# Scores of the second block's mixer as three products of rounded parts, split by VectorE at the end of each rotation

## The chip, the cores and the metric

One core of a Trainium2 chip runs one program. The metric is the device time of one execution in microseconds, lower is better. TensorE (PE) multiplies, VectorE (DVE) and ScalarE (ACT) work elementwise, GpSimd (POOL) does one kind of operation here, and SyncE (SP) issues most transfers.

## The reference

Two transformer stacks run one after the other on 512 tokens of 1024 channels. The change lies in the mixer of the second one: a differential attention (queries `dq`, keys `dk`) and a sparse attention (queries `nq`; keys `kc` compressed, `ks` selected, `kw` of a window). Cut to what matters:

```python
def apply_rope(x, cos, sin):
    x1, x2 = xf[..., :half], xf[..., half:]
    return jnp.concatenate([x1 * cos - x2 * sin, x2 * cos + x1 * sin], axis=-1)

dq, dk = apply_rope(dq, c4, s4), apply_rope(dk, c4, s4)
nq = apply_rope(nq, c3, s3)
k_cmp = compress(apply_rope(kc_, c3, s3), cmp_pe_k, cmp_k_w1, cmp_k_w2)
k_sel, k_win = apply_rope(ks_, c3, s3), apply_rope(kw_, c3, s3)

s  = jnp.einsum('bqhcd,bkhcd->bhcqk', qb, k) * scale        # differential scores
sc = jnp.einsum('bqghd,bcgd->bqghc', qb, kc) * scale        # compressed
ss = jnp.einsum('bqghd,bqgnld->bqghnl', qb, ksel) * scale   # selected
sw = jnp.einsum('bqghd,bkgd->bqghk', qb, kwb) * scale       # window
```

All is fp32.

## The kernel before

Activations lie transposed, channels on the 128 partitions and tokens along the free dimension. Weights come as slabs of 128 x 1024: SP loads one into `raw` (two buffers), ScalarE rounds it to `w_hi` (fp32r, a shorter fp32 that TensorE multiplies in one pass), GpSimd subtracts, `w_lo = raw - w_hi` (line 517, two halves of 512 columns per slab), and TensorE multiplies three times: high by high, high by low, low by high (lines 542 to 544, `product`). Scores, flips and values of the attentions are plain F32 products.

The second block's mixer is written by hand for each engine in the same frame. `E_PLAN` spreads the projections of the input weights (`q`, `k`, `v`, `nq`, `ks`, ... each 8 products deep) over 96 halves and 6 before them. 48 steps run over them. Steps 0 to 15 are the differential attention: 4 heads p, 4 blocks i of 128 queries, width w = 128 (i + 1). Steps 16 to 47 are the sparse attention: 4 pairs of heads, 4 blocks, two branches (selected, window). In the first group a half holds some 5 products, in the second one or two. I call them the dense and the sparse part.

In step s TensorE runs, in program order: the scores of s (`e_scores`, two heads in the two halves of the array's rows, line 989), the projections of half 2s, the transposes of the probabilities of s - 1 (`e_flip`, L998), half 2s + 1, and the values of s - 1 (`e_values`, L1026 and L1035). Among the projections stand short turns, one of them `cs`: the compressed scores of a pair of heads, four products of `QT` with `kcmp` (L961), at steps 15, 21, 30 and 38.

VectorE's order in step s is: `maxima` of s (L1794), what half 2s has finished, `e_take` of s - 1 (copies the flipped probabilities to `turned`, L2215 and L2217), additions of rotations that ended in half 2s - 1, `e_shares` of s, half 2s + 1, `e_combine` (dense part alone), additions of half 2s.

A rotation goes like this: TensorE's projection ends; VectorE multiplies it out of PSUM by sine and cosine (L2151, L2152); ScalarE swaps the halves of each head through `tmp` (L1471, four pieces); VectorE adds both (L2108, in `e_second`) and raises `rope_ready`. There are 15: q, k and nq four times each, kc, ks and kw. `q` and `nq` go to `QT`, `k` to `KTT` (named KT in the trace), two buffers each; `ks` and `kw` to `k_sel` and `k_win`. VectorE's `link` makes it wait for its own last instruction.

Of the kernel before, what the change touches and what calls it, by code (L numbers as in the profile page):

```python
# [32 lines left out]
F32 = mybir.dt.float32  # L33
F32R = mybir.dt.float32r
I32 = mybir.dt.int32
ALU = mybir.AluOpType
# [3 lines left out]
P = 128  # L40
S = 512
# [4 lines left out]
HEAD = 64  # L46
# [13 lines left out]
CQ = 2 * 32  # L60
# [257 lines left out]
E_ROPE = {}  # L318
# [28 lines left out]
def build(nc, slabs, x_in, params_in, consts_in, pos1_in, pos2_in, rel_in, lam_in, y_out):  # L347
    n_slabs = slabs.shape[0]
    rel_rows = nc.dram_tensor("rel_rows", (8, E_LEN), F32, kind="Internal").ap()
    with ExitStack() as stack:  # L350
        def sb(name, shape, dt=F32, scope=stack):
            return scope.enter_context(nc.sbuf_tensor(name, [P] + list(shape), dt))
# [6 lines left out]
        SC = stack.enter_context(nc.psum_tensor("score_banks", [P, 4, S], F32))  # L359
# [4 lines left out]
        u_hi, u_lo = sb("u_hi", [KT, S], F32R), sb("u_lo", [KT, S], F32R)  # L364
        raw = sb("raw", [2, SLAB])
        w_hi, w_lo = sb("w_hi", [2, SLAB], F32R), sb("w_lo", [2, SLAB], F32R)
        cos1, sin1, cos2, sin2 = (sb(n, [S]) for n in ("cos1", "sin1", "cos2", "sin2"))
        consts, params = sb("consts", [N_CONST]), sb("params", [N_PARAM])
        ident_r, strict_r = sb("ident_r", [P], F32R), sb("strict_r", [P], F32R)
        region = ExitStack()  # L370
        q_t, k_t = sb("q_t", [2, S], F32, region), sb("k_t", [2, S], F32, region)
        region.close()
        region = ExitStack()
        QT, KTT = sb("QT", [2, S], F32, region), sb("KT", [2, S], F32, region)
        QM, KM = sb("QM", [2, S], F32, region), sb("KM", [2, S], F32, region)
        region.close()
        hold = stack.enter_context(nc.sbuf_tensor("region_qk", [P, 8 * S], F32))
        del hold
# [2 lines left out]
        tmp = sb("tmp", [4, S])  # L381
# [9 lines left out]
        region = ExitStack()  # L391
# [5 lines left out]
        region = ExitStack()  # L397
# [4 lines left out]
        inner.close()  # L402
        region.close()
        region = ExitStack()
        k_sel, k_win = sb("k_sel", [S], F32, region), sb("k_win", [S], F32, region)
        V_sel, V_win = sb("V_sel", [NB, P], F32, region), sb("V_win", [NB, P], F32, region)
        kcmp, V_cmp = sb("kcmp", [CQ], F32, region), sb("V_cmp", [P], F32, region)
        o_raw = sb("o_raw", [S], F32, region)
# [4 lines left out]
        left = ExitStack()  # L413
        x2 = sb("x2", [2, S], F32, left)
        left.close()
        left = ExitStack()
# [3 lines left out]
        region = ExitStack()  # L420
# [4 lines left out]
        region = ExitStack()  # L425
        m_hi, m_lo = sb("m_hi", [KT, S], F32R, region), sb("m_lo", [KT, S], F32R, region)
        region.close()
        hold = stack.enter_context(nc.sbuf_tensor("region_m", [P, 2 * KT * S + 4], F32))
        del hold
        region = ExitStack()  # L430
        sq, acc, acc2 = sb("sq", [2, S], F32, region), sb("acc", [S], F32, region), sb("acc2", [S], F32, region)
        region.close()
        region = ExitStack()
        soft = sb("soft", [2, 2, S], F32, region)
        region.close()
        region = ExitStack()
# [3 lines left out]
        hold = stack.enter_context(nc.sbuf_tensor("region_n", [P, 4 * S], F32))  # L440
# [17 lines left out]
        swapped, rope_ready = sem("swapped"), sem("rope_ready")  # L458
# [15 lines left out]
        scored, maxed, weighed = sem("scored"), sem("maxed"), sem("weighed")  # L474
# [53 lines left out]
        def _(pe):  # L528
# [398 lines left out]
            def e_turn(name, p):  # L927
                at = e_banks[name, p]
                if name in TURNED:
                    pe.wait_ge(gemm_free, done[TURNED[name], p])  # L930
                bank = open_ring(at)
                if name in ("vt", "vst", "vwt"):
                    for t in range(NB):
                        last = pe.transpose(bank[:, t * P:(t + 1) * P], VT[:, t * P:(t + 1) * P], ident)
                elif name == "gt":
                    for t in range(NB):
                        last = pe.transpose(bank[:, t * 24:(t + 1) * 24], VT[0:24, t * P:(t + 1) * P], ident[0:24, 0:24])
                elif name == "tk":
                    for t in range(2):
                        last = pe.transpose(bank[:, t * CC:(t + 1) * CC], hs[0:CC, t * P:(t + 1) * P], ident[0:CC, 0:CC])  # L940
                elif name == "w2":
                    pe.wait_ge(hid_ready, p + 1)
                    w2 = PC[("w2_k", "w2_v")[p]].start
                    for t in range(2):
                        cols = params[:, w2 + HEAD * t:w2 + HEAD * (t + 1)]
                        if p == 0:
                            last = pe.matmul(bank[0:HEAD, 0:CC], cols, hidT[:, t, :], start=(t == 0), stop=(t == 1))
                    for g in range(2 * p):
                        for t in range(2):
                            cols = params[:, w2 + HEAD * t:w2 + HEAD * (t + 1)]  # L950
                            last = pe.matmul(bank[0:CMP_BLOCKS, HEAD * g:HEAD * (g + 1)],
                                             hidT[:, t, CMP_BLOCKS * g:CMP_BLOCKS * (g + 1)], cols,
                                             start=(t == 0), stop=(t == 1))
                elif name == "ns":
                    pe.wait_ge(sub_sq, p + 1)
                    last = pe.matmul(bank, ones, sq_e[:, :], start=True, stop=True)
                elif name == "cs":
                    pe.wait_ge(rope_ready, E_ROPE["nq", p])
                    pe.wait_ge(gemm_free, done["w2", 0])
                    for i in range(NB):  # L960
                        last = pe.matmul(bank[:, i * CQ:(i + 1) * CQ], QT[:, p % 2, i * P:(i + 1) * P], kcmp[:, :],  # L961
                                         start=True, stop=True)
                elif name == "pct":
                    pe.wait_ge(pc_ready, p + 1)
                    for i in range(NB):
                        last = pe.transpose(bank[0:CQ, i * P:(i + 1) * P], pc[:, i, :], ident)
                close_ring(last, at, name, p)
# [8 lines left out]
            def e_scores(s):  # L976
                p, i, br, w = e_step(s)
                if s >= 2:
                    pe.wait_ge(taken, E_BASE + s - 1)
                if br == 0:  # L980
                    keys, need = KTT[:, p % 2, :], max(E_ROPE["q", p], E_ROPE["k", p])
                else:
                    keys = (k_sel, k_win)[br - 1][:, :]
                    need = max(E_ROPE["nq", p], E_ROPE[("ks", "kw")[br - 1], 0])
                if i == 0:
                    pe.wait_ge(rope_ready, need)
                for head in range(2):
                    rows = slice(HEAD * head, HEAD * (head + 1))
                    pe.matmul(SC[:, 2 * (s % 2) + head, 0:w], QT[rows, p % 2, i * P:w], keys[rows, 0:w], start=True,  # L989
                              stop=True, skip_group_check=True).then_inc(scored, 1)  # L990

            def e_flip(s):
                p, i, br, w = e_step(s)
# [600 lines left out]
        def _(dve):  # L1594
            c = Counts()

            def link(ins):


                ins.then_inc(dve_step, 1)  # L1600
                c.link.now += 1
                dve.wait_ge(dve_step, c.link.at())
# [496 lines left out]
            def rotated(name, p):  # L2099
                return {"q": QT[:, p % 2, :], "nq": QT[:, p % 2, :], "k": KTT[:, p % 2, :], "ks": k_sel[:, :],  # L2100
                        "kw": k_win[:, :], "kc": sq_e[:, :]}[name]

            def e_second(name, p):
                if name in ROTATED:
                    n = E_ROPE[name, p]
                    dve.wait_ge(swapped, n)
                    dst = rotated(name, p)
                    dve.tensor_tensor(dst, dst, tmp[:, 2 + n % 2, :], ALU.add).then_inc(rope_ready, 1)  # L2108
                elif name == "tk":

                    dve.wait_ge(hid_exp, p + 1)
# [370 lines left out]
```

## Time and profile before

| what | us |
|---|---|
| median of three runs | 2082.27 |
| the runs | 2082.26, 2082.27, 2084.47 |
| the profiled execution's own time | 2084.69 |
| its span, first to last instruction | 2082.9 |
| TensorE busy | 2029.1 |
| VectorE, ScalarE, GpSimd busy | 993.9, 904.2, 865.3 |

A busy time is a sum over the whole span; what ends last in a stage is read from that stage's waits. In a timeline's row the bracket gives how long the engine stood idle ahead of it, and whose instruction released it. Matmuls are pipelined, so their rows overlap: the pace is read from one row's start to the next one's, not from the duration. Line numbers are those of the kernel before.

### The profile page before, as it was taken

The page shows a single profiled execution, that of the slowest core. Times are in us where ns is not written, and L with a number is a line of the kernel's source. Part 1 is how long each engine was busy: PE and PEld are TensorE (multiplying, and loading weights), DVE is VectorE, ACT ScalarE, POOL GpSimd, SP SyncE. Part 2 cuts the span into 40 slices and gives each one's busy share as a digit, 9 for nine tenths or more (in the row PEclk, how much of TensorE's full clock was granted, in tenths as well). Part 3 has the DMA queues.
Part 4 walks back from the last instruction along what each step waited for, and adds up shares of the span by engine and source line. Part 5 has one row for each costly group of instructions (what it writes and reads, how often), then busy time and mean ns, then how long its engine had stood idle before and what let it go on. Part 6 is the DMA issues. An engine that isn't in the chain of part 4 may idle for free.

```text
span 2082.9 us, 28463 instructions
## 1 busy us (share of the span) xinstructions
PE 2029.1 (97%) x9900; PEld 1596.8 (77%) x9900; DVE 993.9 (48%) x1563; ACT 904.2 (43%) x1760; POOL 865.3 (42%) x648
## 2 busy tenths in 40 slices
PE   9999999999999999999999999998989999999997
PEld 6777688888887766688888887776667878888886
DVE  6444555322264678652312265666555563223133
ACT  5444543323343664552323356765553343223234
POOL 3222345444454322244444454542114554545454
PEclk9999999999999999999999999999999999999999
DMA  4222122322222111022223232321102322232323
GB/s 157 65 70 84 58 100 93 101 92 101 91 100 91 64 58 42 31 92 100 96 97 100 91 101 71 112 92 41 42 31 71 101 91 97 95 101 92 101 94 109
DMA packets 50580, 177.87 MB, mean 85 GB/s; under 512 B 5536, under 2 KB 5800, under 8 KB 50480
## 3 DMA queue, kind: packets, MB, share of 16 engines
q1 hardware_dynamic: 48096, 172.07, 24.7%
q10 hardware_dynamic: 2384, 4.43, 0.6%
q8 instruction: 67, 1.10, 0.2%
q14 instruction: 33, 0.27, 0.0%
HBM read 174.36 MB, written 2.12 MB: 85 GB/s over the span
## 4 chain that ended last, share of the span: by engine, by line
issue 46%; PE 31%; POOL 19%; DVE 2%; POOLq 1%; ACT 1%; DVEq 0%; ACTq 0%
POOL w_lo L517 19%; PE gemm_banks L542 9%; PE gemm_banks L544 9%; PE gemm_banks L543 9%; PE score_banks L989 1%; PE out_bank L1035 1%; PE score_banks L998 1%; DVE turned L2217 1%; POOLq L511 0%; ACT tmp L1471 0%; POOLq L516 0%; DVE score_banks L1794 0%; DVE x L2313 0%; PE out_bank L1026 0%; PE gemm_banks L961 0%
## 5 line engine op out<-in xcount | busy, mean ns | idle before, releaser
L517 POOL TENSOR_TENSOR w_lo<-raw,w_hi 128x512 fp32r<-128x512 f32 x644 | 865.1, 1365 | 1200.4 <-ACT w_hi L1106 1200.2
L1106 ACT ACTIVATE w_hi<-raw 128x512 fp32r<-128x512 f32 x644 | 370.8, 623 | 782.5 <-PE gemm_banks L544 777.9
L542 PE MATMUL gemm_banks<-h_hi,w_hi 128*128 128x512 f32 x1512 | 612.8, 405 | 4.6 <-POOL w_lo L517 3.0
L544 PE MATMUL gemm_banks<-h_hi,w_lo 128*128 128x512 f32 x1512 | 590.5, 391 | 0.0
L543 PE MATMUL gemm_banks<-h_lo,w_hi 128*128 128x512 f32 x1512 | 589.8, 390 | 0.0
L542 PEld LDWEIGHTS gemm_banks<-h_hi,w_hi 128*128 128x128 f32 x1512 | 282.8, 187 | 98.2 <-issue 35.4
L542 PE MATMUL gemm_banks<-u_hi,w_hi 128*128 128x512 f32 x864 | 339.3, 393 | 5.6 <-POOL w_lo L517 1.5
L543 PE MATMUL gemm_banks<-u_lo,w_hi 128*128 128x512 f32 x864 | 336.3, 389 | 0.0
L544 PE MATMUL gemm_banks<-u_hi,w_lo 128*128 128x512 f32 x864 | 336.3, 389 | 0.0
L544 PEld LDWEIGHTS gemm_banks<-h_hi,w_lo 128*128 128x128 f32 x1512 | 282.8, 187 | 62.5
L543 PEld LDWEIGHTS gemm_banks<-h_lo,w_hi 128*128 128x128 f32 x1512 | 283.4, 187 | 55.7 <-issue 2.9
L1690 DVE TENSOR_TENSOR x<-gemm_banks,x 128x512 f32<-128x512 f32 x112 | 77.4, 691 | 312.5 <-PE gemm_banks L544 311.4
L542 PEld LDWEIGHTS gemm_banks<-u_hi,w_hi 128*128 128x128 f32 x864 | 162.3, 188 | 43.0 <-issue 2.7
L544 PEld LDWEIGHTS gemm_banks<-u_hi,w_lo 128*128 128x128 f32 x864 | 162.2, 188 | 34.2
L543 PEld LDWEIGHTS gemm_banks<-u_lo,w_hi 128*128 128x128 f32 x864 | 162.3, 188 | 33.6 <-issue 0.5
L1894 DVE TENSOR_TENSOR u_lo<-tmp,u_hi 128x512 fp32r<-128x512 f32 x86 | 108.4, 1261 | 125.6 <-ACT u_hi L1304 108.6
L1208 ACT ACTIVATE probs<-score_banks,top 128x128 f32<-128x128 f32 (+3 forms) x192 | 99.6, 524 | 133.4 <-DVE top L1794 131.5
L1216 ACT ACTIVATE probs<-probs,share 128x128 f32<-128x128 f32 (+3 forms) x160 | 81.1, 554 | 77.8 <-DVE share L1816 36.0
L1618 DVE TENSOR_TENSOR tmp<-gemm_banks,rstd 128x512 f32<-128x512 f32 x52 | 36.0, 692 | 141.0 <-PE gemm_banks L544 139.6
L1886 DVE SCALAR_TENSOR_TENSOR tmp<-gemm_banks,rstd 128x512 f32<-128x512 f32 x64 | 44.3, 692 | 121.0 <-PE gemm_banks L544 118.3
L1637 DVE TENSOR_TENSOR acc<-acc,sq 128x512 f32<-128x512 f32 x51 | 70.8, 1389 | 11.1 <-ACT sq L1124 9.3
L1794 DVE CUSTOM_DVE_ANT_0 score_banks<-score_banks,sin 128x128 f32<-128x128 f32 (+3 forms) x96 | 45.4, 514 | 39.3 <-PE score_banks L989 39.1
(317 smaller groups left out, 1869.0 us busy)
## 6 DMA issues: line engine op xcount, KB each, us to landing
raw<-slabs SPq DMA_DIRECT2D x322, 512.0 KB, 3.3
table<-rel_rows ACTq DMA_DIRECT2D x4, 512.0 KB, 3.5
x<-x_t SPq DMA_DIRECT2D x4, 256.0 KB, 7.0
x<-x_t ACTq DMA_DIRECT2D x4, 256.0 KB, 7.2
cos<-pos SPq DMA_DIRECT2D x2, 256.0 KB, 10.1
y_t<-x SPq DMA_DIRECT2D x2, 256.0 KB, 2.8
y_t<-x ACTq DMA_DIRECT2D x2, 256.0 KB, 2.7
y_t<-x SPq DMA_DIRECT2D x1, 512.0 KB, 2.8
```

Source lines behind the costliest of these rows:

```text
L517: pool.tensor_tensor(w_lo[:, j, part], raw[:, j, part], w_hi[:, j, part].bitcast(F32), ALU.subtract).then_inc(slab_split, 1)
L542: pe.matmul(out, high, rhs_hi, start=first, stop=False)
L543: pe.matmul(out, high, rhs_lo, start=False, stop=False)
L544: return pe.matmul(out, low, rhs_hi, start=False, stop=last)
L1106: act.activation(w_hi[:, m % 2, part], raw[:, m % 2, part], ACT.Copy).then_inc(slab_hi, 1)
L1208: act.activation(probs[:, b, head, 0:w], SC[:, 2 * b + head, 0:w], ACT.Exp, bias=top[:, b, head:head + 1], scale=-1.0, accum_out=mass[:, b ...
L1216: act.activation(probs[:, b, head, 0:w], probs[:, b, head, 0:w], ACT.Copy, scale=share[:, b, head:head + 1]).then_inc(evened, 1)
L1637: dve.tensor_tensor(sums[:, :], sums[:, :], sq[:, c.acc.slot, :], ALU.add).then_inc(acc_ready, 1)
L1690: dve.tensor_tensor(x[:, j, :], bank, x[:, j, :], ALU.add).then_inc(gemm_free, 1)
L1794: last = dve.tensor_tensor_reduce(z, z, masks[head], -1.0, 3e38, ALU.add, ALU.min, top[:, b, head:head + 1])
L1886: dve.scalar_tensor_tensor(tmp[:, s, :], result(), 0.0, rstd[:, :], ALU.max, ALU.mult).then_inc(gemm_free, 1)
L1894: dve.tensor_tensor(u_lo[:, j, :], tmp[:, 2 + s, :], u_hi[:, j, :].bitcast(F32), ALU.subtract).then_inc(act_lo, 1)
```

## The change

At the end of each rotation but that of `kc` VectorE no longer raises `rope_ready` with the addition: it copies the sum to an fp32r tile (high), waits, subtracts it from the sum into a second fp32r tile (low), and raises the semaphore with that. The scores become three products for each head, high queries by high keys, high by low, low by high, that accumulate in PSUM. A step of 128 columns runs over 256 columns of keys. The compressed scores, whose keys stay F32, become two F32 products each, with the high and with the low queries. The low tiles lie where the sums lay, the high ones where tiles of the first block lay (`QM`, `KM`, `cos1`); the high window keys go to `KT_hi`.

```diff
...
@@ -373,6 +382,10 @@
         region = ExitStack()
         QT, KTT = sb("QT", [2, S], F32, region), sb("KT", [2, S], F32, region)
         QM, KM = sb("QM", [2, S], F32, region), sb("KM", [2, S], F32, region)
+        region.close()
+        region = ExitStack()
+        QT_lo, KT_lo = sb("QT_lo", [2, S], F32R, region), sb("KT_lo", [2, S], F32R, region)
+        QT_hi, KT_hi = sb("QT_hi", [2, S], F32R, region), sb("KT_hi", [2, S], F32R, region)
         region.close()
         hold = stack.enter_context(nc.sbuf_tensor("region_qk", [P, 8 * S], F32))
         del hold
...
@@ -958,8 +974,10 @@
                     pe.wait_ge(rope_ready, E_ROPE["nq", p])
                     pe.wait_ge(gemm_free, done["w2", 0])
                     for i in range(NB):
-                        last = pe.matmul(bank[:, i * CQ:(i + 1) * CQ], QT[:, p % 2, i * P:(i + 1) * P], kcmp[:, :],
-                                         start=True, stop=True)
+                        pe.matmul(bank[:, i * CQ:(i + 1) * CQ], QT_hi[:, p % 2, i * P:(i + 1) * P].bitcast(F32),
+                                  kcmp[:, :], start=True, stop=False)
+                        last = pe.matmul(bank[:, i * CQ:(i + 1) * CQ], QT_lo[:, p % 2, i * P:(i + 1) * P].bitcast(F32),
+                                         kcmp[:, :], start=False, stop=True)
                 elif name == "pct":
                     pe.wait_ge(pc_ready, p + 1)
                     for i in range(NB):
@@ -978,16 +996,22 @@
                 if s >= 2:
                     pe.wait_ge(taken, E_BASE + s - 1)
                 if br == 0:
-                    keys, need = KTT[:, p % 2, :], max(E_ROPE["q", p], E_ROPE["k", p])
+                    keys, need = (KT_hi[:, p % 2, :], KT_lo[:, p % 2, :]), max(E_ROPE["q", p], E_ROPE["k", p])
                 else:
-                    keys = (k_sel, k_win)[br - 1][:, :]
+                    keys = ((k_sel_hi[:, :], k_sel_lo[:, :]), (KT_hi[:, 0, :], k_win_lo[:, :]))[br - 1]
                     need = max(E_ROPE["nq", p], E_ROPE[("ks", "kw")[br - 1], 0])
                 if i == 0:
                     pe.wait_ge(rope_ready, need)
-                for head in range(2):
-                    rows = slice(HEAD * head, HEAD * (head + 1))
-                    pe.matmul(SC[:, 2 * (s % 2) + head, 0:w], QT[rows, p % 2, i * P:w], keys[rows, 0:w], start=True,
-                              stop=True, skip_group_check=True).then_inc(scored, 1)
+
+                n = max(w, 2 * P)
+                for queries, part in ((QT_hi, 0), (QT_hi, 1), (QT_lo, 0)):
+                    for head in range(2):
+                        rows = slice(HEAD * head, HEAD * (head + 1))
+                        last = pe.matmul(SC[:, 2 * (s % 2) + head, 0:n], queries[rows, p % 2, i * P:w],
+                                         keys[part][rows, 0:n], start=(queries is QT_hi and part == 0),
+                                         stop=queries is QT_lo, skip_group_check=True)
+                        if queries is QT_lo:
+                            last.then_inc(scored, 1)
 
             def e_flip(s):
                 p, i, br, w = e_step(s)
@@ -2100,12 +2124,24 @@
                 return {"q": QT[:, p % 2, :], "nq": QT[:, p % 2, :], "k": KTT[:, p % 2, :], "ks": k_sel[:, :],
                         "kw": k_win[:, :], "kc": sq_e[:, :]}[name]
 
+            def parts_of(name, p):
+                return {"q": (QT_hi[:, p % 2, :], QT_lo[:, p % 2, :]), "nq": (QT_hi[:, p % 2, :], QT_lo[:, p % 2, :]),
+                        "k": (KT_hi[:, p % 2, :], KT_lo[:, p % 2, :]), "ks": (k_sel_hi[:, :], k_sel_lo[:, :]),
+                        "kw": (KT_hi[:, 0, :], k_win_lo[:, :])}[name]
+
             def e_second(name, p):
                 if name in ROTATED:
                     n = E_ROPE[name, p]
                     dve.wait_ge(swapped, n)
                     dst = rotated(name, p)
-                    dve.tensor_tensor(dst, dst, tmp[:, 2 + n % 2, :], ALU.add).then_inc(rope_ready, 1)
+                    added = dve.tensor_tensor(dst, dst, tmp[:, 2 + n % 2, :], ALU.add)
+                    if name == "kc":
+                        added.then_inc(rope_ready, 1)
+                    else:
+                        high, low = parts_of(name, p)
+                        link(added)
+                        link(dve.tensor_copy(high, dst))
+                        dve.tensor_tensor(low, dst, high.bitcast(F32), ALU.subtract).then_inc(rope_ready, 1)
                 elif name == "tk":
 
                     dve.wait_ge(hid_exp, p + 1)
```

VectorE at the rotation of nq2 (the queries of the third pair of heads) in step 28, before: the addition stands between the copy `turned` and the shares (`ISA` rows are the maxima).

```order
L2217 COPY turned<-score_banks 128x2x256
L2108 TENSOR_TENSOR QT<-QT,tmp 128x512
L2224 RECIPROCAL share<-mass 128x2
L2229 TENSOR_TENSOR share<-share,gates 128x2
L1794 ISA score_banks,top<-score_banks,sin 128x384
```

The same place of the changed kernel:

```order
L2253 COPY turned<-score_banks 128x2x256
L2137 TENSOR_TENSOR QT<-QT,tmp 128x512
L2143 CAST QT_hi<-QT 128x512
L2144 TENSOR_TENSOR QT_lo<-QT,QT_hi 128x512
L2260 RECIPROCAL share<-mass 128x2
L2265 TENSOR_TENSOR share<-share,gates 128x2
L1818 ISA score_banks,top<-score_banks,sin 128x384
```

Two instructions of 512 columns came in between the addition and the shares; nothing else moved. At q0 and k0 the same two follow each addition, at k0 ahead of VT's way out of PSUM (L2154 before, L2190 now).

TensorE in step 30 before: the selected scores at 512 columns, the compressed scores, and the next projection.

```order
L1035 MATMUL out_bank<-turned,V_sel 64x128 x6
L989 MATMUL score_banks<-k_sel,QT 128x512 x2
L961 MATMUL gemm_banks<-kcmp,QT 128x64 x4
L542 MATMUL gemm_banks<-h_hi,w_hi 128x512
L543 MATMUL gemm_banks<-h_lo,w_hi 128x512
```

The same place of the changed kernel (`k_sel_hi` and `k_sel_lo` are the parts of the selected keys):

```order
L1059 MATMUL out_bank<-turned,V_sel 64x128 x6
L1010 MATMUL score_banks<-k_sel_hi,QT_hi 128x512 x2
L1010 MATMUL score_banks<-k_sel_lo,QT_hi 128x512 x2
L1010 MATMUL score_banks<-k_sel_hi,QT_lo 128x512 x2
L977 MATMUL gemm_banks<-kcmp,QT_hi 128x64
L979 MATMUL gemm_banks<-kcmp,QT_lo 128x64
L977 MATMUL gemm_banks<-kcmp,QT_hi 128x64
L979 MATMUL gemm_banks<-kcmp,QT_lo 128x64
L977 MATMUL gemm_banks<-kcmp,QT_hi 128x64
L979 MATMUL gemm_banks<-kcmp,QT_lo 128x64
L977 MATMUL gemm_banks<-kcmp,QT_hi 128x64
L979 MATMUL gemm_banks<-kcmp,QT_lo 128x64
```

One pair of F32 products became three pairs, and four F32 products became eight; the order of everything else is as it was.

## Rows read from the trace of the kernel before

**Rows 1.** The page's first section: busy us, share of the span, instructions.

```profile
PE 2029.1 (97%) x9900; PEld 1596.8 (77%) x9900; DVE 993.9 (48%) x1563; ACT 904.2 (43%) x1760; POOL 865.3 (42%) x648
```

**Rows 2.** TensorE's waits, 1240 to 1580 us: total, times, longest.

```profile
PE out_bank L1035 <- DVE turned L2217: 10.3, 10, 2.9
PE score_banks L998 <- ACT probs L1216: 4.3, 4, 2.2
```

**Rows 3.** TensorE's timeline, steps of 512 and 128 columns: start, us, what.

```profile
1333.31 1.13 PE L989 MATMUL score_banks<-KT,QT 64*128 64x512 f32 x4
1334.37 0.51 PE L542 MATMUL gemm_banks<-h_hi,w_hi 128*128 128x512 f32 x1
...
1342.70 0.49 PE L989 MATMUL score_banks<-KT,QT 64*128 64x128 f32 x4
1343.12 0.50 PE L542 MATMUL gemm_banks<-h_hi,w_hi 128*128 128x512 f32 x1
```

**Rows 4.** TensorE's timeline, first block: rounded and F32 pair, 256 and 512 columns.

```profile
41.19 0.39 PE L652 MATMUL score_banks<-fox,fox_of 64*128 64x256 f32 x2
...
41.93 0.50 PE L542 MATMUL gemm_banks<-h_hi,w_hi 128*128 128x512 f32 x1
...
53.73 0.50 PE L652 MATMUL score_banks<-fox,fox_of 64*128 64x512 f32 x2
...
55.02 0.50 PE L542 MATMUL gemm_banks<-h_hi,w_hi 128*128 128x512 f32 x1
```

**Rows 5.** TensorE's timeline: one set of compressed scores and what follows.

```profile
1406.28 1.00 PE L961 MATMUL gemm_banks<-kcmp,QT 128*128 128x64 f32 x8
1407.09 0.48 PE L542 MATMUL gemm_banks<-h_hi,w_hi 128*128 128x512 f32 x1
```

**Rows 6.** VectorE by line: ns min/median/max, first and last start, forms.

```profile
L1735 DVE TENSOR_SCALAR fox<-turned x1: 422/422/422, 1.5 to 1.5; 128x512 fp32r<-128x512 f32 x1
L2284 DVE TENSOR_SCALAR m_hi<-tmp x8: 1398/1402/1404, 1590.6 to 1666.8; 128x512 fp32r<-128x512 f32 x8
L1894 DVE TENSOR_TENSOR u_lo<-tmp,u_hi x86: 693/1367/1437, 283.5 to 2039.8; 128x512 fp32r<-128x512 f32 x86
```

**Rows 7.** Timelines of VectorE and TensorE at nq1, nq2, nq3.

```profile
1434.30 0.66 PE L998 MATMUL score_banks<-consts,probs 128*128 128x128 f32 x4 [1.57 <-ACT probs L1216]
...
1475.91 0.69 DVE L2108 TENSOR_TENSOR QT<-QT,tmp 128x512 f32<-128x512 f32 x1 [3.15 <-ACT tmp L1471]
1476.52 0.16 DVE L2224 RECIPROCAL share<-mass 128x2 f32<-128x2 f32 x1
...
1478.08 0.87 PE L998 MATMUL score_banks<-consts,probs 128*128 128x128 f32 x6 [2.18 <-ACT probs L1216]
...
1518.34 0.69 DVE L2108 TENSOR_TENSOR QT<-QT,tmp 128x512 f32<-128x512 f32 x1 [3.77 <-ACT tmp L1471]
...
1520.95 1.55 PE L1035 MATMUL out_bank<-turned,V_sel 128*64 128x128 f32 x12 [2.94 <-DVE turned L2217]
```

**Rows 8.** Timelines of VectorE, GpSimd and TensorE at k0.

```profile
1269.49 0.69 DVE L2108 TENSOR_TENSOR KT<-KT,tmp 128x512 f32<-128x512 f32 x1 [3.00 <-ACT tmp L1471]
1270.10 0.68 DVE L2154 TENSOR_TENSOR VT<-gemm_banks,rstd 128x512 f32<-128x512 f32 x1
...
1270.19 2.53 POOL L517 TENSOR_TENSOR w_lo<-raw,w_hi 128x512 fp32r<-128x512 f32 x2 [1.22 <-ACT w_hi L1106]
...
1270.84 0.66 PE L934 MATMUL gemm_banks<-consts,VT 128*128 128x128 f32 x4 [1.35 <-DVE VT L2154]
```

**Rows 9.** Timelines behind q1: VectorE's copy and TensorE's values.

```profile
1300.61 0.42 DVE L2215 COPY turned<-score_banks 128x256 f32<-128x256 f32 x1
...
1301.60 0.61 PE L1026 MATMUL out_bank<-turned,V 128*128 128x128 f32 x4
```

**Rows 10.** Stretches: from:to, us, PE busy (instructions), granted clock, DMA share, GB/s.

```profile
1479.40:1482.80 3.40, 3.40 (x20) 0.50 0.00 0
...
1520.40:1527.20 6.80, 6.25 (x26) 0.50 0.00 0
```

More of the change, by code:

```diff
@@ L366, in build @@
         w_hi, w_lo = sb("w_hi", [2, SLAB], F32R), sb("w_lo", [2, SLAB], F32R)
-        cos1, sin1, cos2, sin2 = (sb(n, [S]) for n in ("cos1", "sin1", "cos2", "sin2"))
+        region = ExitStack()
+        cos1 = sb("cos1", [S], F32, region)
+        region.close()
+        region = ExitStack()
+        k_sel_hi = sb("k_sel_hi", [S], F32R, region)
+        region.close()
+        hold = stack.enter_context(nc.sbuf_tensor("region_cos", [P, S], F32))
+        del hold
+        sin1, cos2, sin2 = (sb(n, [S]) for n in ("sin1", "cos2", "sin2"))
         consts, params = sb("consts", [N_CONST]), sb("params", [N_PARAM])
@@ L375, in build @@
         QM, KM = sb("QM", [2, S], F32, region), sb("KM", [2, S], F32, region)
+        region.close()
+        region = ExitStack()
+        QT_lo, KT_lo = sb("QT_lo", [2, S], F32R, region), sb("KT_lo", [2, S], F32R, region)
+        QT_hi, KT_hi = sb("QT_hi", [2, S], F32R, region), sb("KT_hi", [2, S], F32R, region)
         region.close()
@@ L404, in build @@
         region = ExitStack()
-        k_sel, k_win = sb("k_sel", [S], F32, region), sb("k_win", [S], F32, region)
+        left = ExitStack()
+        k_sel, k_win = sb("k_sel", [S], F32, left), sb("k_win", [S], F32, left)
+        left.close()
+        k_sel_lo, k_win_lo = sb("k_sel_lo", [S], F32R, region), sb("k_win_lo", [S], F32R, region)
         V_sel, V_win = sb("V_sel", [NB, P], F32, region), sb("V_win", [NB, P], F32, region)
```

## The prediction, made before the changed kernel ran

> **What bounds the kernel now.** I read the page's first section, then TensorE's waits and timelines of the second block's mixer, where every changed line runs. TensorE is busy 97% of the span and no other engine half of it [rows 1]: work added to TensorE lengthens the run unless it falls into one of its waits, and another engine's work counts only where TensorE waits for it. Between 1240 and 1580 us those waits are few and have an owner: 10.3 us in ten waits of the value products for VectorE's copies `turned`, 4.3 us in four waits of the flips for ScalarE's `probs` [rows 2]. So the change has two prices: what it does to TensorE's own stream, and what it puts into VectorE's queue ahead of the copies and shares that TensorE waits for.
>
> **Scores, 48 steps of two heads (12 of each width).** A step lasts from its first row to the next product's: 0.42 us at 128 columns, 1.06 at 512 [rows 3]. That is 0.21 us of entering and leaving plus 0.213 per 128 columns, so 0.63 at 256 and 0.85 at 384. The new products are pairs of heads on rounded (fp32r) parts. The first block already runs such a pair ahead of an F32 pair of the same shape: those steps last 41.93 - 41.19 = 0.74 at 256 columns and 55.02 - 53.73 = 1.29 at 512 [rows 4]. Less the F32 steps, one rounded pair costs 0.115 at 256 and 0.23 at 512; I put 0.17 at 384. The change runs 128-column steps at 256. New steps: 0.21 + 3 x 0.115 = 0.555 (twice), 0.21 + 3 x 0.17 = 0.72, 0.21 + 3 x 0.23 = 0.90. Against 0.42, 0.63, 0.85 and 1.06 that is +0.135, -0.075, -0.13, -0.16: -0.23 for four steps, x 12 = **-2.8 us**. The lower bound takes a rounded pair as exactly a quarter of an F32 pair, 0.053 per 128 columns: 12 x (33 - 40) x 0.053 = -4.5.
>
> By the Trainium skill, FP8 and Floating Point Precision, section TensorE Precision Notes, true FP32 takes four passes through the array. By that rule three products for four passes give the -4.5 and the total below would be 1.7 us less; the rounded pair in the trace, 0.23 us at 512 where a quarter of the F32 pair is 0.213, does not quite agree.
>
> **Compressed scores (`cs`), four times.** Each of four F32 products becomes two, with QT_hi and with QT_lo. The four now last 1407.09 - 1406.28 = 0.81 us [rows 5]; as many again cost 0.8 to 0.9, x 4 = +3.2 to +3.6, **+3.4**. No idle hides them for certain: the waits behind them start from TensorE's own flips, which move along. TensorE's stream alone thus gets 0.6 us longer: what three rounded products save, the doubled compressed product and the padded 128-column steps give back.
>
> **The split, 14 rotations on VectorE.** After each addition stand now a CAST and a subtraction, each behind a wait on the one before. Uncovered by other traffic a rounding pass of this shape took 422 ns, the subtraction's kind 693 at the least; but the eight roundings that follow one another in the merge took 1402 each, and the median subtraction that yields a rounded low part 1367 [rows 6]. Today the next instruction starts 0.61 after an addition (1475.91 to 1476.52 [rows 7]); then it starts after 0.69 + 0.42 + 0.61 and two short waits: **1.15 us later**, and with the long durations 0.69 + 1.40 + 1.29 - 0.61 = 2.8 later.
>
> Where does that reach TensorE? In the sparse part the additions of nq1, nq2 and nq3 stand directly in front of what TensorE waits for. At nq2 the addition waits for ScalarE's swap until 1475.91, the shares follow it, ScalarE normalises, and TensorE stands 2.18 us until 1478.08; at nq1 likewise 1.57 until 1434.30; at nq3 the addition stands ahead of the maxima and the copy that TensorE awaits 2.94 us until 1520.95 [rows 7]. Queued behind the added pair on VectorE are exactly these shares, maxima and copies, and nothing idles between addition and release. GpSimd has no split there. Three times 1.15: **+3.45**.
>
> At k0 the addition ends at 1270.18, and VectorE takes VT out of PSUM right behind it, for which TensorE stands 1.35 us until 1270.84 [rows 8]. Here GpSimd starts two halves of a weight split at 1270.19, 2.53 us long. So the pair meets GpSimd: 1.15 if that does nothing, 2.8 by the long durations, and if each of the two waits out a whole half (2.53 / 2 = 1.27), 0.69 + 1.69 + 1.88 - 0.61 = 3.65. I take **+2.8**, the value of the rows of the same kind.
>
> The Trainium skill, SBUF — State Buffer, section Who interferes with whom, says that a VectorE copy in its two-port mode, or with two SBUF inputs, and a GpSimd instruction hold a shared port as an exclusive lock for their whole length. By that rule k0 would cost the 3.65; the trace's 1402 against 422 agrees in kind, though it shows about one microsecond of waiting, not 1.27. The rule speaks against doing the split on VectorE beside GpSimd's weights.
>
> At q1 the copy `turned` ends at 1301.03 and the values start at 1301.60 [rows 9]; VectorE is occupied almost without a break from the addition to that copy, so 1.15 - 0.57 = +0.6 shows. The other nine (q0, k1, q2, k2, q3, k3, ks, nq0, kw) lie in the dense part, where weight products of several microseconds stand between a step's scores and its flip and no such wait shows; if the long durations apply they may still cost something. I allow 0 to 2.4 for them and take 0.8: **+1.4** with q1. If their cover is gone, each costs 1.15.
>
> **TensorE's clock.** The granted clock was 0.50 (1.2 instead of 2.4 GHz) from 1479.4 to 1482.8, behind the wait of 2.18 us, and from 1520.4 to 1527.2, behind the wait of 2.94 [rows 10]; behind the wait of 1.57 it stayed up. With the added pair the wait at nq1 becomes 2.7 and that at k0 about 4.1, both longer than the 2.18 that was followed by a fall. A stretch of 3.4 us at half rate does 1.7 us of work, so 1.7 lost for each, less what falls into later waits; nq2's stretch may double. Bounds 0 to +5.1 (three stretches); I take **+2.0**.
>
> **Sum.** -2.8 + 3.4 + 3.45 + 2.8 + 1.4 + 2.0 = +10.25 us. The profiled execution's own time is 2084.69 (span 2082.9 and 1.8 around it); it lies 2.42 above the median 2082.27 and near the slowest run shown, 2084.47. 2084.69 + 10.25 = 2094.9, less 2.42: **2092.5 us**.
>
> **The rivals.**
> 1. VectorE's pair stays covered: not slower. The place is the three nq waits and k0's. If the last to arrive there were ScalarE with its own work (it is the one named for two of them) or something else that takes 1.15 us longer than the addition's followers, the pair costs nothing and only TensorE's stream is left: -2.8 + 3.4 = +0.6, 2082.9, no change by the bound below. For it: the waits name ScalarE, and VectorE is under half busy. Against: the addition itself waits for ScalarE and everything up to TensorE's release follows it in sequence. It decides from 1.15 us of cover at each place; I see none. Chance 0.13.
> 2. TensorE gains the full quarter and the doubled compressed products fall into the waits behind three of the four: -4.5 + 0.85 = -3.65, and the pair covered as in 1: 2078.6, just faster. Two things must hold together. Chance 0.05.
> 3. The port and the clock weigh fully: k0 at 3.65, the nine others 2.4, three half-rate stretches: -2.8 + 3.4 + 3.45 + 3.65 + 3.0 + 5.1 = +15.8, 2098.1 or more. For it: in the dense part ScalarE rounds weights directly behind each swap, so GpSimd's halves start as the additions end. Chance 0.13.
> 4. It doesn't do what it says: products on rounded parts run at the rate of F32. Then a 512 step takes 0.21 + 3 x 0.85 = 2.8 instead of 1.06, and the 48 steps some 55 us more. The first block's rounded pairs [rows 4] exclude it nearly. Chance 0.01.
>
> **How the numbers follow.** What this kernel's measurement can tell from no change is about 0.2%, 4.2 us. Forecast 0.68, rivals 0.13, 0.05, 0.13, 0.01. The range's lower end: -4.5 + 3.2 + 3.45 + 1.15 = +3.3, 2085.6; its upper end, rival 3, 2098.1. I give 2085.6 to 2098.5, which leaves out rivals 1, 2 and 4 and little else. Slower than 2086.4: the forecast less its lowest edge, with rivals 3 and 4, 0.80. Within 0.2%: rival 1 and that edge, 0.14. Faster: rival 2 and a rest, 0.06.
>
> **What would show it.** Right: score steps of 0.55, 0.55, 0.72 and 0.90 us; 16 instead of 8 rows in each `cs` and some 0.85 us more; CASTs of 0.42 in the sparse part, near 1.4 behind k0; the waits at nq1, nq2 and nq3 longer by about 1.15 and the one at k0 by 1.2 to 3.7; half-rate clock behind the k0 and nq1 waits. Wrong: waits at these four places as long as before, or CASTs that reach TensorE nowhere; a `cs` that grows without moving what follows; score steps far from 0.55 at 128 columns; or new waits in the dense part that sum to more than 3 us.

## The result and the profile after

The changed kernel takes **2111.89 us** (2107.74 to 2113.31, four runs) against 2083.37 (2082.26 to 2084.53, four runs) for the kernel before on the same chip: ratio **1.0133 [1.0121, 1.0145]**, some 28 us slower. Forecast were 2092.5 us, 2085.6 to 2098.5: the sign was right, and the loss is nearly three times the forecast, outside the range.

The profiled execution of after took 2107.74 us, 23.1 more than that of before. The other three runs lie 3 to 6 us higher at lower mean clocks (0.989 to 0.991 where the profiled one has 0.994); what the trace explains is the 23.

The engines' busy time, from the page's first section (compare [rows 1]):

```profile
PE 2035.1 (97%) x10028; PEld 1610.4 (76%) x10028; DVE 1020.9 (48%) x1591; ACT 903.7 (43%) x1760; POOL 866.6 (41%) x648
```

TensorE is busy 6.0 us more of a span that is 23.0 longer, so most of the loss is waiting. TensorE's waits in the second block's mixer, 1240 to 1610 us (total, times, longest; compare [rows 2]):

```profile
PE out_bank L1059 <- DVE turned L2253: 11.5, 10, 4.3
PE score_banks L1022 <- ACT probs L1240: 6.8, 3, 3.5
PE gemm_banks L921 <- POOL w_lo L533: 4.8, 3, 1.8
PE gemm_banks L950 <- DVE VT L2190: 4.6, 1, 4.6
PE out_bank L1050 <- DVE turned L2251: 3.1, 3, 1.3
PE gemm_banks L558 <- POOL w_lo L533: 1.9, 4, 0.8
PE gemm_banks L558 <- DVE kcmp L2206: 1.7, 1, 1.7
PE gemm_banks L558 <- DVE rs L2211: 1.4, 1, 1.4
```

The first two lines are those of [rows 2]; they grew by about the forecast amount, each of the three nq waits by 1.3. The fourth is k0's, 4.6 instead of 1.35 [rows 8], as forecast too. The third, the seventh, the eighth and two of the fifth line's three waits are new, and they stand where the kernel before had next to no waits: between k0 and the sparse part, 1280 to 1400 us, the gaps in TensorE's rows add up to 1.28 us before and 11.39 after. Of the 11.39, 4.85 are the third line's waits for weights (`w_lo`) and 4.85 are waits for VectorE's own copies (`turned` 0.69 and 1.13, `kcmp` 1.67, `rs` 1.36). The scores (L1010) stand in no line: no score product waited for its new parts. What waits is what is queued behind the split.

What the split became on VectorE (ns min/median/max, first and last start; compare [rows 6]):

```profile
L2143 DVE CAST QT_hi<-QT x8: 426/428/1545, 1266.3 to 1542.3; 128x512 fp32r<-128x512 f32 x8
L2143 DVE CAST KT_hi<-KT x4: 1394/1536/1550, 1270.1 to 1372.5; 128x512 fp32r<-128x512 f32 x4
...
L2144 DVE TENSOR_TENSOR QT_lo<-QT,QT_hi x8: 691/693/1664, 1267.8 to 1542.8; 128x512 fp32r<-128x512 f32 x8
L2144 DVE TENSOR_TENSOR KT_lo<-KT,KT_hi x4: 1632/1657/1662, 1271.5 to 1374.1; 128x512 fp32r<-128x512 f32 x4
```

There are two populations. Seven pairs of cast and subtraction (q1, nq0 to nq3, ks, kw) take 0.43 + 0.69 us; the seven others (q0, q2, q3 and all four k) take about 1.54 + 1.66. One of the slow ones, q2, in the timelines of four engines (start, us, engine, line, what, idle before and its releaser):

```profile
1326.62 0.69 DVE L2137 TENSOR_TENSOR QT<-QT,tmp 128x512 f32<-128x512 f32 x1 [2.22 <-ACT tmp L1495]
1327.35 1.54 DVE L2143 CAST QT_hi<-QT 128x512 fp32r<-128x512 f32 x1
1328.92 1.66 DVE L2144 TENSOR_TENSOR QT_lo<-QT,QT_hi 128x512 fp32r<-128x512 f32 x1
1330.51 0.42 DVE L1818 CUSTOM_DVE_ANT_0 score_banks<-score_banks,sin 128x256 f32<-128x256 f32 x1
...
1326.61 1.15 ACT L1130 ACTIVATE w_hi<-raw 128x512 fp32r<-128x512 f32 x2
...
1331.40 0.47 ACT L1232 ACTIVATE probs<-score_banks,top 128x256 f32<-128x256 f32 x1 [2.67 <-DVE top L1818]
...
1332.31 1.14 ACT L1130 ACTIVATE w_hi<-raw 128x512 fp32r<-128x512 f32 x2
...
1327.32 2.71 POOL L533 TENSOR_TENSOR w_lo<-raw,w_hi 128x512 fp32r<-128x512 f32 x2 [3.46 <-ACT w_hi L1130]
1333.02 2.67 POOL L533 TENSOR_TENSOR w_lo<-raw,w_hi 128x512 fp32r<-128x512 f32 x2 [2.99 <-ACT w_hi L1130]
...
1334.33 0.33 PE L921 MATMUL gemm_banks<-w_hi,blk_hi 128*62 128x256 f32 x1 [1.83 <-POOL w_lo L533]
```

Read it from the top. The addition waits for ScalarE's swap. ScalarE goes on from the swap to a slab's `w_hi`, so GpSimd's `w_lo` starts at 1327.32, just as the addition ends. The meeting is systematic, not chance: seven of the eight pairs of q and k meet GpSimd (q1 does not), and in the run with only the split, below, it is the same seven. The cast and the subtraction each come out about a microsecond longer, and the maxima behind them start at 1330.51. ScalarE's `probs` waits 2.67 us for them, its next `w_hi` is queued behind `probs`, GpSimd's next `w_lo` behind that, and at the end TensorE has no weights for 1.83 us. Before, ScalarE's `probs` ran at once and there was no wait at this place:

```profile
1318.79 0.69 DVE L2108 TENSOR_TENSOR QT<-QT,tmp 128x512 f32<-128x512 f32 x1 [2.21 <-ACT tmp L1471]
1319.40 0.43 DVE L1794 CUSTOM_DVE_ANT_0 score_banks<-score_banks,sin 128x256 f32<-128x256 f32 x1
...
1320.79 0.48 ACT L1208 ACTIVATE probs<-score_banks,top 128x256 f32<-128x256 f32 x1
...
1324.51 0.28 PE L905 MATMUL gemm_banks<-w_hi,blk_hi 128*62 128x256 f32 x1
```

The Trainium skill, SBUF — State Buffer, section Who interferes with whom, has VectorE and GpSimd share a port pair as an exclusive lock, for casts in the two-port mode and for instructions with two SBUF inputs. The trace agrees in kind for both, 1.54 for 0.43 and 1.66 for 0.69 us, though each is longer by about one microsecond and not by a whole GpSimd half of 1.28.

The clock. Stretches of after (from:to, us, busy and count by engine, granted clock, DMA share, GB/s; compare [rows 10]):

```profile
1273.10:1276.50 3.40, 2.71 (x9) 2.33 (x10) 1.33 (x3) 0.00 (x0) 0.00 (x0) 0.50 0.46 154
1334.60:1338.00 3.40, 3.40 (x14) 2.22 (x12) 1.51 (x2) 2.95 (x5) 1.94 (x2) 0.50 0.33 105
1382.40:1385.80 3.40, 3.40 (x13) 2.42 (x12) 2.01 (x6) 0.57 (x1) 2.81 (x3) 0.50 0.45 154
```

Six such stretches of 3.4 us lie in the mixer, 20.5 us at 1.2 GHz where before had 10.2; the three shown are in the dense part, which had none, the others behind nq1, nq2 and nq3. Ten more microseconds at half speed are some 5 us of work lost, an estimate. Together: waits +16.8 (37.3 us of gaps in the mixer for 20.5), clock about +5, TensorE's own stream +0.7 at full rate (scores -2.9, `cs` +3.5), of 23.

### The profile page after: what moved, and what is told of

Read it like the earlier page. It is cut to its first block, busy times and chain, and to the rows that moved or that the text cites. A ratio compares the mean times of both kernels' runs of the same rounds, so it can differ in the third digit from the quotient of the medians.

```text
span 2105.9 us, 28747 instructions
## 1 busy us (share of the span) xinstructions
PE 2035.1 (97%) x10028; PEld 1610.4 (76%) x10028; DVE 1020.9 (48%) x1591; ACT 903.7 (43%) x1760; POOL 866.6 (41%) x648
## 4 chain that ended last, share of the span: by engine, by line
issue 46%; PE 31%; POOL 19%; DVE 2%; ACT 1%; POOLq 1%; DVEq 0%; ACTq 0%
POOL w_lo L533 19%; PE gemm_banks L558 9%; PE gemm_banks L560 9%; PE gemm_banks L559 9%; PE score_banks L1010 1%; PE out_bank L1059 1%; PE score_banks L1022 1%; DVE turned L2253 1%; POOLq L527 0%; ACT tmp L1495 0%; POOLq L532 0%; DVE score_banks L1818 0%; DVE x L2349 0%; PE out_bank L1050 0%; PE gemm_banks L979 0%
```

## The experiments

Two theories stood at the start. A: VectorE's pair in its place costs the time. B: the new products on TensorE, or the clock that follows them, cost it. Where no other unit is named, figures are us; a difference from before is the ratio less one times the median of before on that chip. By the same reckoning the whole change costs 27.7. The edits are cut to what matters; they are against after, those with memsets against the kernel with only the split.

**Each half of the change alone.** Only the split, scores as before (both parts go into tiles that nobody reads):

```diff
-for queries, part in ((QT_hi, 0), (QT_hi, 1), (QT_lo, 0)): ...
+pe.matmul(SC[...], QT[rows, p % 2, i * P:w], keys[rows, 0:w], start=True, stop=True)
 link(dve.tensor_copy(high, dst))
 dve.tensor_tensor(low, dst, high.bitcast(F32), ALU.subtract).then_inc(rope_ready, 1)
```

> The scores and cs go back to single products in F32, as before; after each rotation's add (kc apart) VectorE still rounds the sum and subtracts, but into two tiles that nobody reads, and only then raises the rotation's count. The output is the reference's. Theory A, VectorE's pair in its place (a slow pair beside GpSimd's subtraction, with maxima and the take queued behind it, and ScalarE's weights behind those): nearly the whole difference stays, +22 to +28 us against before, with TensorE idle for some 37 us of the mixer (20.5 before, 37.3 after) and 5 or 6 half-rate stretches in it. Theory B, the new products on TensorE and the clock that goes with them: within 5 us of before. The forecast's own sum without its TensorE terms: +9.65.

Only the products:

```diff
-added = dve.tensor_tensor(dst, dst, tmp[...], ALU.add); ... tensor_copy(high, dst); subtract
+dve.tensor_tensor(high, dst, tmp[...], ALU.add).then_inc(rope_ready, 1)
-for queries, part in ((QT_hi, 0), (QT_hi, 1), (QT_lo, 0)):
+for k in range(3):    # QT_hi and the keys' high part each time
```

> The addition writes its sum rounded, straight into the high part, and the pair is gone; every product that used a low part uses the high one in its place, in the scores and in cs, so TensorE does as many products of the same shapes as in after, on other numbers: the output is not the reference's. VectorE's queue is that of before. Theory A: +1.0 us against before by TensorE's stream alone (scores -1.9 to -2.6, cs +3.55), with waits and half-rate stretches as before: -2 to +3. Theory B: most of the +28 stays, +15 or more.

Measured: split alone 1.0124 [1.0107, 1.0141], +25.9; products alone 0.9995 [0.9986, 1.0005], -1.0. B is out, and A holds nearly the whole loss. The products' new forms did what the forecast said: the steps last 0.55, 0.55, 0.72 and 0.89.

**The two parts of the mixer.**

```diff
-if name == "kc":
+if name not in ("q", "k"):    # dense only; sparse only: in ("q", "k", "kc")
     added.then_inc(rope_ready, 1)
```

> Only the first part of the mixer (steps 0 to 15) is changed: the rotations of q and k are split and their scores are three products; nq, ks, kw and cs stay as before. The output is the reference's. Theory A, the loss sits at the eight rotations among the short steps: scores -0.9, k0's wait +3.2, ten further waits +10.1, half-rate stretches +5: +15 to +22 us. Theory B, loss in proportion to the products: a third, about +9 or less. The forecast's own sum for this part: -0.9 + 2.8 + 1.4 + 1 = +4.3.

> The reverse: q and k stay F32, and nq, ks and kw are split, the scores of steps 16 to 47 are three products and cs has eight. The output is the reference's. Theory A: scores -1.9, cs +3.55, the three waits for nq +3.95, clock unchanged: +4 to +8 us. Theory B: two thirds of the loss or more, +17. The two halves should add up to the whole, +28, unless one part's delays hide the other's.

Measured: dense 1.0090 [1.0073, 1.0107], +18.8; sparse 1.0040 [1.0026, 1.0054], +8.3, just above what was expected (its half-rate stretches came to 20.5 us, where the clock had been taken as unchanged). The sum, 27.1, is the whole within the noise. Two thirds of the loss sit in the part for which the forecast had allowed less, q and k in the dense part. In the sparse-only run the dense gaps are those of before, 1.28: ks, nq0 and kw cost nothing.

**Place or collision?** The pair is replaced by two memsets, in the split-only kernel:

```diff
-link(dve.tensor_copy(high, dst))
-dve.tensor_tensor(low, dst, high.bitcast(F32), ALU.subtract).then_inc(rope_ready, 1)
+link(dve.memset(both[:, 0:460], 0.0))
+dve.memset(both[:, 0:860], 0.0).then_inc(rope_ready, 1)
```

> As the run with only the split (scores and cs single F32 products), but the rounding and the subtraction after each rotation's add are two memsets of 460 and 860 columns into a tile nobody reads: VectorE is held for some 1.0 to 1.3 us by my estimate (0.91 us for 1024 columns of 64 partitions in before; 0.43 + 0.69 is the undisturbed pair), without reading anything GpSimd could be in the way of. Output the reference's. Theory A1, the length of the collided pair (3.2 us) is what hurts: nq's three waits +3.45, k0 +1, the dense waits 0 to 2, clock 0 to 2: +4 to +8. Theory A2, anything ahead of maxima in VectorE's queue hurts, collided or not: +18 or more.

> The same, but the seven rotations whose pair collided in after (q0, k0, k1, q2, k2, q3, k3) get four memsets of 1024 columns, about as long as their collided pair (3.2 us, by my estimate 2.8 to 3.7). VectorE is as late as in after, and GpSimd's own subtraction is left alone, if memsets do. Theory A1, VectorE's lateness alone: as with the split, +20 to +28. A rival, that GpSimd's weights late by the collision (1.46 for 1.28 us) are the cause: below +12.

The memsets keep their length beside GpSimd (VectorE by line, ns min/median/max, then one place, q2, on VectorE and GpSimd):

```profile
L2134 DVE MEMSET QM<- x14: 442/442/442, 1268.1 to 1536.0; 128x460 f32 x14
...
L2135 DVE MEMSET QM<- x14: 775/775/775, 1268.8 to 1536.7; 128x860 f32 x14
...
1326.60 0.44 DVE L2134 MEMSET QM<- 128x460 f32 x1 [0.16 <-DVE QT L2128]
1327.29 0.78 DVE L2135 MEMSET QM<- 128x860 f32 x1 [0.24 <-DVE QM L2134]
...
1326.45 2.53 POOL L533 TENSOR_TENSOR w_lo<-raw,w_hi 128x512 fp32r<-128x512 f32 x2 [3.47 <-ACT w_hi L1122]
```

This agrees with the Trainium skill, SBUF — State Buffer, section Who interferes with whom, by which a VectorE instruction with at most one SBUF input, outside the two-port modes, does not contend with GpSimd.

From the addition's end, waits included, the memsets hold VectorE 1.62 each time, where the undisturbed pair holds it 1.19. Measured: 1.0077 [1.0061, 1.0092], +16.0. That meets neither expectation (4 to 8, or 18 and more). Its waits from 1288 to 1400:

```profile
PE gemm_banks L921 <- POOL w_lo L533: 2.9, 3, 1.8
PE gemm_banks L558 <- POOL w_lo L533: 1.8, 3, 0.9
PE out_bank L1042 <- DVE turned L2242: 0.9, 1, 0.9
```

So even uncollided work in this place reaches TensorE, by the same weights. The long fill, meant to be as long as the collided pair, came out longer, 4.77 instead of 3.23 (four memsets of 0.91, each behind a wait of 0.28), and cost 1.0187 [1.0171, 1.0202], +39, above the 20 to 28 expected for 3.2. VectorE's lateness is enough by itself: GpSimd's pair of halves took 2.51 to 2.54 at six of the seven places (at k0 the late addition fell into it, 3.96). On a line between the two memset runs the split's hold would cost some +27, an estimate, and the split alone cost 25.9; the rival, GpSimd's own slowing, is not needed.

With the run with only the split they make a series. Dense waits with k0's, above before, against the time VectorE is held there from the end of the addition (eight rotations, q1 always at the short length):

| work | held, us | TensorE's added waits, us | share |
|---|---|---|---|
| two memsets | 8 x 1.62 = 13.0 | 1.55 + 4.34 = 5.9 | 0.45 |
| split only, seven collided | 7 x 3.23 + 1.19 = 23.8 | 3.21 + 9.50 = 12.7 | 0.53 |
| four memsets | 7 x 4.77 + 1.62 = 35.0 | 6.33 + 14.78 = 21.1 | 0.60 |

About half of what VectorE is late reaches TensorE, already at the shortest hold; what a still shorter one costs no run shows. It is not half at every place. At k0 nearly all of it comes through (1.55 of 1.62). At q0 next to nothing does as long as the hold fits into the 3.00 that VectorE stood idle before k0's addition [rows 8]. VectorE at q0 and k0, in after and with four memsets:

```profile
1267.78 1.66 DVE L2144 TENSOR_TENSOR QT_lo<-QT,QT_hi 128x512 fp32r<-128x512 f32 x1
1269.36 0.68 DVE L2137 TENSOR_TENSOR KT<-KT,tmp 128x512 f32<-128x512 f32 x1
...
1270.57 0.91 DVE L2137 MEMSET KM<- 128x1024 f32 x1 [0.28 <-DVE QM L2137]
1271.40 0.63 DVE L2128 TENSOR_TENSOR KT<-KT,tmp 128x512 f32<-128x512 f32 x1
```

The collided pair of q0 (3.21) ends about when k0's addition was due; the four memsets (4.77) make that addition late too, and k0's wait grows by 6.33.

**The pair moved in VectorE's queue.** First only behind the next step's maxima, in the dense part (`e_parts` is the pair by itself, its code stands with the next run):

```diff
 maxima(E_BASE + s, ...)
+if s in AFTER_MAXIMA:    # {2: q1, 3: k1, 5: q2, 6: k2, 9: q3, 10: k3}
+    e_parts(*AFTER_MAXIMA[s])
```

> After, with one thing moved: in the dense part the pairs of q1, k1, q2, k2, q3 and k3 stand behind the next step's maxima instead of ahead of it (steps 2, 3, 5, 6, 9, 10), the scores waiting for a count of their own; q0, k0, ks, kw and nq's pairs stand as in after. Output the reference's. The chain proposed for the dense part is: the pair ahead of maxima makes ScalarE's probs late, the next slab's w_hi stands behind probs on ScalarE, GpSimd's w_lo behind that, and TensorE waits for weights. If that is the main path, the three waits for w_lo in front of blk's products (1.19, 1.84, 1.82 us in after) go, and the dense part's idle time falls from 11.4 to 4 or less: +17 to +22 us against before. Rival, that the pair delays all that is behind it alike (the take of turned and the evictions, which free TensorE's banks, still stand behind it, and the pair still lies beside GpSimd): the dense idle time stays above 8 us, +24 to +28.

Measured: 1.0102 [1.0085, 1.0119], +21.2. Its waits from 1288 to 1400:

```profile
PE gemm_banks L564 <- POOL w_lo L539: 2.5, 3, 1.3
PE gemm_banks L927 <- POOL w_lo L539: 1.3, 1, 1.3
PE out_bank L1056 <- DVE turned L2262: 1.3, 1, 1.3
PE gemm_banks L564 <- DVE kcmp L2217: 0.7, 1, 0.7
PE gemm_banks L564 <- DVE rs L2222: 0.4, 1, 0.4
```

The time is in the band of the maxima chain, but the dense gaps fell to 6.1, not to 4, and one of the three waits in front of the blocks' products (L921 in after, L927 here) stayed. So the chain is a main path and not the only one. The pairs also got shorter here, as they came later into GpSimd's subtraction (q3's no longer disturbed at all); how much of the gain is that, and how much the maxima, these runs do not separate.

Then ten pairs to places where VectorE was idle or GpSimd was:

```diff
+def e_parts(name, p):
+    dve.wait_ge(rope_ready, E_ROPE[name, p])
+    link(dve.tensor_copy(high, dst))
+    dve.tensor_tensor(low, dst, high.bitcast(F32), ALU.subtract).then_inc(parts_ready, 1)
+AFTER_V = {0: k0, 1: k1, 2: k2, 3: k3}    # behind that head's V eviction
+AFTER_STEP = {2: q1, 5: q2, 9: q3, 20: nq1, 29: nq2, 37: nq3}
-pe.wait_ge(rope_ready, need)
+pe.wait_ge(parts_ready, need)
```

> After, with the same pairs and the same products, but ten of the fourteen pairs stand later in VectorE's queue, where it was idle or GpSimd was: k0 to k3 behind the eviction of the same head's V, q1, q2, q3 at the ends of steps 2, 5 and 9, nq1 to nq3 at the ends of steps 20, 29 and 37; the scores and cs wait for a count of their own, the swaps for the add's as before. Output the reference's. Theory A (place): TensorE's stream +1.0, the three nq waits, k0's and the dense waits as in before, up to 3 us left at k1, k2 and k3 by VectorE's full stretch there: 0 to +5 us against before. If the sheer amount of VectorE's work were the cause: still +15 or more.

Measured: 1.0007 [0.9998, 1.0016], +1.5 (-0.4 to +3.3). The same work costs 28 us in one place and at most some 3 in another. All its waits from 1288 to 1405:

```profile
PE gemm_banks L564 <- POOL w_lo L539: 1.2, 2, 0.8
PE score_banks L1016 <- DVE KT_lo L2147: 0.4, 1, 0.4
```

VectorE's timeline at q2's pair:

```profile
1325.62 0.49 DVE L2286 SCALAR_TENSOR_TENSOR probs<-probs,share 128x256 f32<-128x256 f32 x1 [0.58 <-ACT probs L1540]
1326.02 0.42 DVE L2146 CAST QT_hi<-QT 128x512 fp32r<-128x512 f32 x1
1326.48 0.69 DVE L2147 TENSOR_TENSOR QT_lo<-QT,QT_hi 128x512 fp32r<-128x512 f32 x1
1328.19 0.69 DVE L2154 TENSOR_TENSOR KT<-KT,tmp 128x512 f32<-128x512 f32 x1 [1.02 <-ACT tmp L1501]
```

Behind the combination the pair takes 1.15 from its first row to its end, undisturbed, and ends a microsecond before the next addition. Only k1's comes late for its scores, by 0.4.

Last, the same with what the products-only run had left to gain:

```diff
-"nq": (QT_hi[:, p % 2, :], QT_lo[:, p % 2, :])      # and cs on both parts
+"nq": (QT_hi[:, p % 2, :], KT_lo[:, p % 2, :])      # the F32 sum stays, cs as before
-n = max(w, 2 * P)
+n = w
```

> The same, and cs stays on the F32 sum as in before (nq's low part goes to a free tile instead of over the sum), and the score steps of 128 keys run 128 columns instead of 256. Output the reference's. Scores -4.0 at most at full rate (33.0 for 37.0, with the products of the products-only run), cs 0: if the places cost nothing, -2 to -4.5 us against before; with the 0 to 4 us that the places may still cost, -4.5 to +1. If it is slower than +3, the place theory has left out something.

Measured: 0.9995 [0.9985, 1.0004], -1.0 (-3.1 to +0.8), 11 runs. It is inside the expectation and not to be told from before. A step of 128 columns in it (TensorE's timeline):

```profile
1344.40 0.33 PE L1015 MATMUL score_banks<-KT_hi,QT_hi 64*128 64x128 f32 x2
1344.54 0.30 PE L1015 MATMUL score_banks<-KT_lo,QT_hi 64*128 64x128 f32 x2
1344.65 0.31 PE L1015 MATMUL score_banks<-KT_hi,QT_lo 64*128 64x128 f32 x2
1344.89 0.50 PE L564 MATMUL gemm_banks<-h_hi,w_hi 128*128 128x512 f32 x1
```

0.49 from the first row to the next product; padded to 256 it is 0.55, in F32 0.42 [rows 3].

The runs side by side; gaps are summed from TensorE's rows (those over 0.05), half rate is the time at a clock of 0.5 in the mixer:

| kernel | ratio | k0's wait | dense gaps | nq1 to nq3 | half rate |
|---|---|---|---|---|---|
| before | 1 | 1.35 | 1.28 | 6.69 | 10.2 |
| after | 1.0133 | 4.56 | 11.39 | 10.65 | 20.5 |
| split only | 1.0124 | 4.56 | 10.78 | 10.25 | 17.1 |
| products only | 0.9995 | 1.35 | 1.37 | 7.08 | 3.4 |
| dense only | 1.0090 | 4.56 | 12.73 | 6.68 | 13.7 |
| sparse only | 1.0040 | 1.35 | 1.28 | 10.63 | 20.5 |
| two memsets | 1.0077 | 2.90 | 5.62 | 11.41 | 23.9 |
| four memsets | 1.0187 | 7.68 | 16.06 | 11.43 | 47.8 |
| behind maxima | 1.0102 | 4.56 | 6.14 | 10.63 | 17.1 |
| late | 1.0007 | 1.46 | 2.00 | 7.08 | 3.4 |
| late, F32 cs | 0.9995 | 1.47 | 2.03 | 7.06 | 3.4 |

## Why the prediction was right in sign and wrong in size

- **TensorE's stream: right.** Score steps 0.553, 0.548, 0.725 and 0.902 against 0.555, 0.555, 0.72 and 0.90; their sum fell by 1.9 in the trace, and by 2.9 (35.5 to 32.6) with every step at its full-rate length, against 2.8. `cs` lasts 1.71 instead of 0.81 [rows 5], +0.89 each time against +0.85. The products-only run agrees with the sum of the two: -1.0 (-2.9 to +1.0), with 6.8 us less at half rate than before in the profiled runs.
- **nq1 to nq3: right, a little small.** 1.57, 2.18 and 2.94 [rows 7] became 2.88, 3.49 and 4.28, +1.3 each against 1.15. The sparse-only run has the same three (the last 4.26).
- **k0: right.** +3.2 against 2.8. Cast and subtraction came out at 1.39 and 1.63, the one as long as the long roundings of [rows 6], the other longer than the long subtractions there.
- **q1: right.** Its wait is 0.7 against 0.6.
- **The failed step: the nine other rotations, "0 to 2.4 for them and take 0.8".** They cost some 9.4 in waits (10.1 in the dense part less q1's 0.7), and the half-rate stretches behind those waits. Four of the nine were covered as forecast (q0, ks, nq0, kw); the 9.4 fall to k1, q2, k2, q3 and k3, 1.9 each. The reason given was that weight products of several microseconds stand between a step's scores and its flip. They do stand there, but they hang on the delayed engine themselves, in two ways that carry about half each. Their weights are made by ScalarE and GpSimd, and ScalarE makes them behind a `probs` that waits for the maxima behind the pair (4.85 us in three waits, none at that place before; ahead of them `probs` stood 4.18, 2.67 and 3.91 for the maxima). And VectorE's copies behind the pair (`turned`, `kcmp`, `rs`), for which TensorE's next products wait, come late directly (4.16 us, and q1's 0.69). Two errors met: no wait at a place was read as slack at that place, where in the series above about half of the lateness comes through; and "if their cover is gone, each costs 1.15" priced them undisturbed, though rival 3 had named the reason why they would collide.
- **The clock: mis-sized.** +2.0 taken, 5.1 the bound, about 5 in the profiled run by half of its 10.2 added microseconds at half rate. Of the three added stretches one lies behind k0, as allowed for, and two behind waits in the dense part that the sum did not have; those behind nq1 to nq3 came to 10.2 us, the same as before, only spread over three.
- **Rival 1**, covered at the nq waits and k0, is refuted by the split-only run. **Rival 3** had the right mechanism and was capped by the same allowance: 2098.1. Rivals 2 and 4 did not come.
- **The forecast's own test** named "new waits in the dense part that sum to more than 3 us" as what would show it wrong; they sum to 10.

How the loss divides: of the split-only 25.9, uncollided work in the same places costs 16.0 (in a fill 0.4 longer than the undisturbed pair), so some 10 or a little more are the collisions' share. That is an estimate from two ratios, each uncertain by some 3 us; no run has the undisturbed pair itself in these places. Both parts go when the pairs are moved.

Open: why the runs of after differ by up to 6 us among themselves (their mean clocks do), and what decides how long the clock stays down. By the mean clocks, 0.989 of 2111 us against 0.994 of 2106, TensorE had some 10 us of full-rate work less in the slower runs, an estimate; so the clock's term is larger in the median run than in the profiled one, by how much no trace shows. Waits of 2.88, 3.49 and 4.28 were followed by 3.4 us at half rate each in after, and nearly the same waits by 6.8 each in the sparse-only run; in the dense-only run the waits at nq2 and nq3, as long as before, were followed by none.

## What to carry to other kernels

Work put on a half-idle engine costs by what stands behind it in that engine's queue: follow the release through every in-order engine, the ones that make the weights too, before calling long products a cover. When a step starts behind an event that also starts another engine's traffic (here a swap, followed by ScalarE's `w_hi` and GpSimd's `w_lo`), the two can meet systematically, here at seven of eight places; look for a place later in the queue, with a count of its own for those who need the result. And where a trace shows an operation in a short and a long population, find out which one the new place belongs to, and use that number for every instance there.

## What the runs showed of the hardware

- Beside GpSimd's subtraction a cast of 512 columns took 1.39 to 1.55 us instead of 0.43, VectorE's subtraction 1.63 to 1.66 instead of 0.69, and GpSimd's pair of halves 2.7 instead of 2.53. Memsets beside the same instructions kept 0.44, 0.78 and 0.91 to the nanosecond.
- A wait of VectorE on its own preceding instruction shows as 0.24 to 0.28 us between memsets, as 0.16 and 0.28 between an addition and a memset of 460 and 1024 columns, and as about 0.03 between addition, cast and subtraction.
- Rounded products of 128 columns are not slow: three pairs in 0.49 us, against 0.55 at 256 columns; the padding only cost time.
